# A transformer pair on one core: first stage reordered, function set chosen by hand, attention with turned signs and one compressed item per head

### What is the reference?

```python
def first_block(x, c, ctx, c_ctx, ada_w, ada_b, norm_mix_g, ...):
    silu_c = jax.nn.silu(c)
    silu_cc = jax.nn.silu(c_ctx)[None]
    ...
        mod = jnp.split((silu_c @ ada_w[l] + ada_b[l])[:, None, :], N_MOD, axis=-1)
        mod_c = jnp.split((silu_cc @ ada_w[l] + ada_b[l])[:, None, :], N_MOD, axis=-1)
        ...
        t_ctx = mixer_inputs(modulate(rmsnorm(xc, norm_mix_g[l]), mod_c[0], mod_c[1]), ...)
        t_lat = mixer_inputs(modulate(rmsnorm(x, norm_mix_g[l]), mod[0], mod[1]), ...)
        x = x + mod[2] * mixer_output(t_lat, context_states(t_ctx), rows, *mix_w)
        x = x + mod[5] * peer(modulate(rmsnorm(x, norm_ffn_g[l]), mod[3], mod[4]), *peer_w)
    ...

def second_block(x, rel_bias, ...):          # two layers
    for layer in range(DEPTH_2):
        x = x + 0.5 * swiglu_half(...)
        h = rms_norm(x, mix_norm[layer])
        if layer % 2 == 0:   # MLA heads (rotary norms) and dilated heads
            ...
        else:                # sliding-window heads with sinks, and NSA heads
            ...
        x = x + mixed
        x = x + 0.5 * swiglu_half(...)

# in nsa_mixer: the compressed branch (31 compressed keys), beside a selected and a windowed branch
    logits = jnp.einsum('bsgrd,bcgd->bgrsc', q, k_c) * scale
    logits = jnp.where(cmp_ok, logits, NEG)
    e = jnp.exp(logits - jnp.max(logits, axis=-1, keepdims=True)) * cmp_ok
    p_cmp = e / jnp.maximum(jnp.sum(e, axis=-1, keepdims=True), TINY)
    o_cmp = jnp.einsum('bgrsc,bcgd->bsgrd', p_cmp, v_c)
    ...
    out = gate[..., 0:1] * o_cmp + gate[..., 1:2] * o_slc + gate[..., 2:3] * o_win
```

### What does the change do?

It has three parts, in one kernel.

In the first stage the modulation rows start earlier, with the squares of x and the context spread between them; VectorE adds squares 0 to 6, so that TensorE sums each input in two matmuls instead of eight. The copies of the bias tables go from VectorE to ScalarE, each table is formed one round later, and its one-hot loads wait for other events. The masks of the mixer are loaded here, into another place. The x and context loads are issued by ScalarE's queue. The mixer's first projection waits tile by tile instead of for all 16 tiles.

ScalarE's function set that holds logarithm and exponential is loaded by hand ahead of the norms and attention, and the Silu set ahead of each feed-forward half.

In attention the query gain, bias tables and masks are negated, so the running maximum becomes a minimum and the exponential takes scale -1; the negation by VectorE goes. The gate is the second scalar of the last scaling. The compressed branch has one item for each head and four query tiles (8 items of 124 columns, maximum, sum and scale by tile), in place of 32 items of 31 columns. These compressed items come first for each pair of heads.

```diff
                     dve.wait_ge(s_hi, n + 1)
                     dve.e.tensor_tensor(lo[:, 0:w], raws[n % NRAW][:, 0:w], hi[:, 0:w].bitcast(F32),
                                         ALU.subtract).then_inc(s_lo, 1)
+
+        def act_log_exp(act):
+
+            act.e.preload_act_table_set("natural_log_exp_and_others")
...
         def sp_first(sp):
             sp.e.dma_start(cols, I["cols"]).then_inc(s_cst, 16)
             sp.e.dma_start(cst, I["cst"][:, 0:CST["iota"][0] + 128]).then_inc(s_cst, 16)
-            sp.e.dma_start(xT, I["xT"]).then_inc(s_ldx, 16)
-            sp.e.dma_start(xc, I["ctxT"]).then_inc(s_ldxc, 16)
 
         def pool_first(pool):
             pool.e.dma_start(relx[0:32, :], I["rel"]).then_inc(s_rel, 16)
+            pool.e.dma_start(scanf, I["scanm"]).then_inc(s_msk, 16)
+            pool.e.dma_start(tri, I["tri"]).then_inc(s_msk, 16)
             for i, (name, nh, _, L) in enumerate(TABLES):
                 if i > 1:
-                    pool.wait_ge(s_tbm, last_chunk[i - 2])
+                    pool_table(pool, i - 2)
                 pool.e.dma_start(ohp[i % 2][0:33, 0:L], I["oh_" + name]).then_inc(s_oh[i % 2], 16)
-                pool.wait_ge(s_tbc, last_chunk[i])
-                a = TAB_AT[name]
-                pool.e.dma_start(scr[a:a + nh * L].rearrange("(h l) -> h l", h=nh),
-                                 tb[i % 2][0:nh, 0:L]).then_inc(s_tab, 16)
-                pool.wait_ge(s_tab, 16 * (i + 1))
+            pool_table(pool, 3)
+            pool_table(pool, 4)
+
+        def pool_table(pool, i):
+
+            name, nh, _, L = TABLES[i]
+            pool.wait_ge(s_tbm, last_chunk[i])
+            pool.wait_ge(s_tbc, last_chunk[i])
+            pool.wait_ge(s_tab, 16 * i)
+            a = TAB_AT[name]
+            pool.e.dma_start(scr[a:a + nh * L].rearrange("(h l) -> h l", h=nh), tb[i % 2][0:nh, 0:L]).then_inc(s_tab, 16)
 
         def pe_table(pe, i):
             for j, (t, a, b) in enumerate(chunks):
...
                     pe.e.matmul(banks[5 + j % 2][0:nh, 0:b - a], relx[0:33, c0:c0 + nh], ohp[i % 2][0:33, a:b], start=True,
                                 stop=True).then_inc(s_tbm, 1)
 
+        def act_table(act, i):
+            for j, (t, a, e_) in enumerate(chunks):
+                if t == i:
+                    nh = TABLES[i][1]
+                    act.wait_ge(s_tbm, j + 1)
+                    act.wait_ge(s_tab, 16 * (i - 1))
+                    act.e.activation(tb[i % 2][0:nh, a:e_], banks[5 + j % 2][0:nh, 0:e_ - a], ACTF.Copy).then_inc(s_tbc, 1)
+
+        def pe_first_sum(pe, j):
+            w, r = ((S, rx), (C, rc))[j]
+            pe.wait_ge(s_fadd, 6 * j + 6)
+            pe.e.matmul(banks[j][:, 0:w], ones, r, start=True, stop=False).then_inc(s_fsum, 1)
+            pe.wait_ge(s_fsq, 8 * j + 8)
+            pe.e.matmul(banks[j][:, 0:w], ones, tmp0[3][:, 0:w], start=False, stop=True).then_inc(s_fsum, 1)
+
         def pe_first(pe):
             pe.wait_ge(s_cst, 32)
-            for k in range(16):
-                w = S if k < 8 else C
-                pe.wait_ge(s_fsq, k + 1)
-                pe.e.matmul(banks[k // 8][:, 0:w], ones, tmp0[k % 4][:, 0:w], start=k % 8 == 0,
-                            stop=k % 8 == 7).then_inc(s_fsum, 1)
             pe.wait_ge(s_sil, 3)
             pe.wait_ge(s_set, 1)
-            pe.wait_ge(s_rel, 16)
             for b in range(4):
                 pe.wait_ge(s_row, b - 1)
                 pe_mod_row(pe, b, banks[2 + b % 2])
-                pe_table(pe, b)
-                pe.wait_ge(s_modt, b)
-                pe_mod_turn(pe, b, banks[4])
+                if b:
+                    pe.wait_ge(s_modt, b - 1)
+                    pe_mod_turn(pe, b - 1, banks[4])
+                    pe.wait_ge(s_rel, 16)
+                    pe_table(pe, b - 1)
+                if b % 2:
+                    pe_first_sum(pe, b // 2)
+            pe.wait_ge(s_modt, 3)
+            pe_mod_turn(pe, 3, banks[4])
+            pe_table(pe, 3)
             pe_table(pe, 4)
 
+        def act_first_square(act, j, k):
+            src, w = ((xT, S), (xc, C))[j]
+            act.wait_ge((s_ldx, s_ldxc)[j], 16)
+            if k > 3:
+                act.wait_ge(s_fadd, 6 * j + max(k - 4, 1))
+            act.wait_ge(s_fsum, 2 * j)
+            act.e.activation(tmp0[k % 4][:, 0:w], src[:, k, :], ACTF.Square).then_inc(s_fsq, 1)
+
+        def act_first_rms(act, j):
+            w, r = ((S, rx), (C, rc))[j]
+            act.wait_ge(s_fsum, 2 * j + 2)
+            act.e.activation(r, banks[j][:, 0:w], ACTF.Ln, scale=1.0 / D, bias=eps).then_inc(s_frms, 1)
+            act.wait_ge(s_frms, 2 * j + 1)
+            act.e.activation(r, r, ACTF.Exp, scale=-0.5).then_inc(s_frms, 1)
+
         def act_first(act):
+            act.e.dma_start(xT, I["xT"]).then_inc(s_ldx, 16)
+            act.e.dma_start(xc, I["ctxT"]).then_inc(s_ldxc, 16)
             act.wait_ge(s_cst, 32)
             act.e.activation(silc, col("c", 0, 16), ACTF.Silu).then_inc(s_sil, 1)
             act.wait_ge(s_sil, 1)
             act.e.activation(sil4[:, :, 0:2], sil3, ACTF.Copy).then_inc(s_sil, 1)
+            act.wait_ge(s_lb, 3)
+            act.e.activation(lbt[:, 32:64], lbt[:, 32:64], ACTF.Exp).then_inc(s_lb, 1)
             act_high(act, AHEAD)
             act.wait_ge(s_set, 1)
-            for j, (src, ld, w, r) in enumerate(((xT, s_ldx, S, rx), (xc, s_ldxc, C, rc))):
-                act.wait_ge(ld, 16)
-                for k in range(8):
-                    act.wait_ge(s_fsum, 8 * j + k - 3)
-                    act.e.activation(tmp0[k % 4][:, 0:w], src[:, k, :], ACTF.Square).then_inc(s_fsq, 1)
-                act.wait_ge(s_fsum, 8 * j + 8)
-                act.e.activation(r, banks[j][:, 0:w], ACTF.Ln, scale=1.0 / D, bias=eps).then_inc(s_frms, 1)
-                act.wait_ge(s_frms, 2 * j + 1)
-                act.e.activation(r, r, ACTF.Exp, scale=-0.5).then_inc(s_frms, 1)
             for b in range(4):
                 act_high(act, 4)
+                for k in range(4):
+                    act_first_square(act, b // 2, 4 * (b % 2) + k)
                 act_mod_row(act, b, banks[2 + b % 2])
-            act.wait_ge(s_lb, 3)
-            act.e.activation(lbt[:, 32:64], lbt[:, 32:64], ACTF.Exp).then_inc(s_lb, 1)
+                if b:
+                    act_table(act, b - 1)
+                if b % 2:
+                    act_first_rms(act, b // 2)
+            act_table(act, 3)
+            act_table(act, 4)
             act.wait_ge(s_m1, 2)
             act_normed(act, 0, hl, tmp0, S, [modt[:, k, 0:1] for k in range(KT)])
             act_normed(act, 1, hcl, tmp0, C, [modt[:, k, 1:2] for k in range(KT)])
...
+        def dve_first_add(dve, j, k):
+            w, r = ((S, rx), (C, rc))[j]
+            dve.wait_ge(s_fsq, 8 * j + k + 1)
+            dve.wait_ge(s_fadd, 6 * j + k - 1 if k > 1 else 0)
+            dve.e.tensor_tensor(r, tmp0[0][:, 0:w] if k == 1 else r, tmp0[k % 4][:, 0:w], ALU.add).then_inc(s_fadd, 1)
...
             dve.wait_ge(s_cst, 32)
             dve.e.tensor_tensor(comb[0:4, :], ident[0:4, 0:2], ident[0:4, 2:4], ALU.add)
             dve.e.tensor_tensor(fg1, col("fin_g", 0, 8), col("n1", 0, 8), ALU.mult)
-            for j, (nm, sc) in enumerate((("mq", 96 ** -0.5), ("dq", 0.125), ("sq", 0.125), ("nq", 0.125))):
-                t = dve.e.tensor_scalar(gsc[:, j:j + 1], col(nm), sc, None, ALU.mult)
+            for j, (nm, sc) in enumerate((("mq", -96 ** -0.5), ("dq", -0.125), ("sq", -0.125), ("nq", -0.125))):
+                dve.e.tensor_scalar(gsc[:, j:j + 1], col(nm), sc, None, ALU.mult)
+            t = dve.e.tensor_scalar(nsink, col("sink", 0, 8), -1.0, None, ALU.mult)
             t.then_inc(s_set, 1)
-            dve.wait_ge(s_sil, 2)
-            dve.e.tensor_tensor(sil4[:, :, 2:4], sil3, sil4[:, :, 0:2].bitcast(F32), ALU.subtract).then_inc(s_sil, 1)
-            dve_low(dve, AHEAD)
-            for b in range(5):
-                if b < 4:
-                    dve_low(dve, 4)
-                for j, (t, a, e_) in enumerate(chunks):
-                    if t == b:
-                        nh = TABLES[b][1]
-                        dve.wait_ge(s_tbm, j + 1)
-                        dve.wait_ge(s_tab, 16 * (b - 1))
-                        dve.e.tensor_copy(tb[b % 2][0:nh, a:e_], banks[5 + j % 2][0:nh, 0:e_ - a]).then_inc(s_tbc, 1)
-                if b < 4:
-                    dve_mod_add(dve, b, banks[4])
-            dve_scaled(dve, 0, 8, "mix_g", 4)
             e0, e1 = lbt[:, 32:48], lbt[:, 48:64]
             l0, l1 = col("lbl", 0, 16), col("lbl", 16, 16)
             dve.e.tensor_tensor(lb, l0, l1, ALU.max).then_inc(s_lb, 1)
             dve.wait_ge(s_lb, 1)
             dve.e.tensor_tensor(e0, l0, lb, ALU.subtract).then_inc(s_lb, 1)
             dve.e.tensor_tensor(e1, l1, lb, ALU.subtract).then_inc(s_lb, 1)
+            dve.wait_ge(s_sil, 2)
```

(141 more changed lines are left out.)

10 lines of the change are left out of this document (4 added, 6 removed).

### What did one profiled run look like?

How to read it: one execution, slowest core, us unless ns; L and a number is a source line. 1 busy time by engine, 2 the same in 40 slices (tenths; PEclk the granted TensorE clock), 3 DMA queues, 4 the chain that set the end, 5 groups by cost and what they waited for, 6 DMA issues and landing times.

```text
span 5055.8 us, 57679 instructions
## 1 busy us (share of the span) xinstructions
PE 4739.6 (94%) x23136; PEld 3733.1 (74%) x23136; DVE 2635.7 (52%) x4869; ACT 2005.4 (40%) x2939; POOL 189.5 (4%) x354
## 2 busy tenths in 40 slices
PE   5998888999988899999999999898999999888999
PEld 2886666778877777788888787366888888655887
DVE  4556554445998766654445443443443443377442
ACT  4566444332336532322223422773322332655321
POOL 0000000000000021200000000000000000000000
PEclk8999999999999999999999999997999999978999
DMA  4112122323437865643333223021333233300232
GB/s 142 61 63 93 64 78 95 125 88 111 138 113 195 209 189 190 189 146 121 121 118 103 95 94 100 22 70 36 99 99 93 96 95 97 116 18 22 96 98 81
DMA packets 269659, 528.24 MB, mean 104 GB/s; under 512 B 149117, under 2 KB 149381, under 8 KB 268753
## 3 DMA queue, kind: packets, MB, share of 16 engines
q1 hardware_dynamic: 109872, 393.37, 24.2%
q0 software_dynamic: 28320, 97.63, 5.9%
q10 hardware_dynamic: 131200, 33.55, 3.0%
HBM read 465.96 MB, written 58.52 MB: 104 GB/s over the span
## 4 chain that ended last, share of the span: by engine, by line
PE 85%; DVE 8%; ACT 4%; issue 3%; DMA 1%; SPq 0%; POOL 0%; DVEq 0%; ACTq 0%; POOLq 0%
PE bank L202 26%; PE bank L204 26%; PE bank L203 25%; PE bank L1297 1%; PE bank L1838 1%; DVE arena L1927 1%; PE bank L1865 1%; PE bank L1850 1%; DVE arena L1521 1%; DVE r L192 1%; PE bank L728 1%; DMA gates_dram<-arena 1%; DVE arena L999 1%; PE bank L1752 0%; ACT L1763 0%
## 5 line engine op out<-in xcount | busy, mean ns | idle before, releaser
L202 PE MATMUL bank<-r,r 128*128 128x512 f32 (+2 forms) x5792 | 2274.5, 393 | 63.1 <-DVE r L279 25.5
L204 PE MATMUL bank<-r,r 128*128 128x512 f32 (+2 forms) x5792 | 2262.4, 391 | 0.0
L203 PE MATMUL bank<-r,r 128*128 128x512 f32 (+2 forms) x5792 | 2255.5, 389 | 0.0
L192 DVE TENSOR_TENSOR r<-arena,r 128x1024 fp32r<-128x1024 f32 (+2 forms) x751 | 902.6, 1207 | 1023.1 <-ACT r L182 1022.7
L202 PEld LDWEIGHTS bank<-r,r 128*128 128x128 f32 x5792 | 1099.4, 190 | 313.7 <-issue 50.9
L182 ACT ACTIVATE r<-arena 128x1024 fp32r<-128x1024 f32 (+2 forms) x751 | 776.1, 1040 | 1269.3 <-PE bank L204 1220.3
L203 PEld LDWEIGHTS bank<-r,r 128*128 128x128 f32 x5792 | 1099.3, 190 | 240.3 <-issue 6.0
L204 PEld LDWEIGHTS bank<-r,r 128*128 128x128 f32 x5792 | 1098.0, 190 | 230.9
L1537 DVE SCALAR_TENSOR_TENSOR arena<-bank,arena 128x512 f32<-128x512 f32 x256 | 188.4, 748 | 172.5 <-PE bank L204 172.2
L1390 ACT ACTIVATE r<-arena 128x512 fp32r<-128x512 f32 x128 | 80.9, 632 | 238.0 <-DVE arena L1571 238.0
L1710 DVE TENSOR_TENSOR arena<-arena,bank 128x512 f32<-128x512 f32 x88 | 60.6, 688 | 210.2 <-PE bank L204 204.4
(11 more groups left out here) (312 smaller groups left out, 3468.4 us busy)
## 6 DMA issues: line engine op xcount, KB each, us to landing
arena<-in_pu_dram SPq DMA_DIRECT2D x128, 512.0 KB, 3.6
arena<-in_pv_dram SPq DMA_DIRECT2D x128, 512.0 KB, 3.8
arena<-in_wf_dram SPq DMA_DIRECT2D x64, 512.0 KB, 3.6
gates_dram<-arena ACTq DMA_DIRECT2D x8, 4096.0 KB, 24.2
arena<-gates_dram POOLq DMA_DIRECT2D x128, 256.0 KB, 3.0
arena<-in_ada_w_dram SPq DMA_DIRECT2D x48, 512.0 KB, 4.6
arena<-in_f1g_dram SPq DMA_DIRECT2D x44, 512.0 KB, 3.5
arena<-in_f1u_dram SPq DMA_DIRECT2D x44, 512.0 KB, 3.5
```

Of the source, the lines that this page charges most:

```text
L192: dve.e.tensor_tensor(lo[:, 0:w], raws[n % NRAW][:, 0:w], hi[:, 0:w].bitcast(F32), ALU.subtract).then_inc(s_lo, 1)
L202: pe.e.matmul(o, l[0], r[0], start=start, stop=False)
L203: pe.e.matmul(o, l[0], r[1], start=False, stop=False)
L204: return pe.e.matmul(o, l[1], r[0], start=False, stop=stop)
```

### How fast was the old version?

| | |
|---|---|
| median of three runs | 5060.78 us (5051.84 to 5065.59) |
| profiled execution: own time / span | 5057.59 us / 5055.8 us |
| mean granted TensorE clock | 0.967 |
| PE busy | 4739.6 us (94%) |
| PE weight load busy | 3733.1 us (74%) |
| DVE busy | 2635.7 us (52%) |
| ACT busy | 2005.4 us (40%) |
| chain that ended last | PE 85%, DVE 8%, ACT 4%, issue 3%, DMA 1% |

### Faster or slower?

Faster: a run takes 2.4% less time than it did.

| | before | after |
|---|---|---|
| median | 5063.18 us (4 runs, 5051.84 to 5071.20) | 4938.85 us (4 runs, 4935.31 to 4944.68) |
| span of the profiled execution | 5055.8 us | 4936.7 us |
| PE busy | 4739.6 us | 4693.5 us |
| DVE busy | 2635.7 us | 2588.1 us |
| ACT busy | 2005.4 us | 1880.7 us |

The ratio is 0.9758 (95% interval 0.9743 to 0.9773): 2.4% faster, 124 us between the medians, 119 us between the two traces. The forecast was 4964 us.

What follows compares the result with a forecast made beforehand. TensorE, 94% busy over the whole span, was taken as the bound, so only its idle or lower-clock stretches could be won. Terms 34 + 12 + 8 + 38 + 5 = 97 us gave 4964 us, between 4925 and 5002.

Steps and rivals of the forecast that it cites:

- last attention: Final attention stage: VectorE loses about 60 us, TensorE then bounds; 28 us of idle time and 10 from the clock, 38 us.
- first stage: Kernel start: normalisation starts about 26 us earlier and about 8 us of projection work slips under it, 34 us.
- function set: Per-head norms: 40 loads of 1283 ns before logarithms and as many before exponentials go; 12 us in rotary norms.
- rotary norms without set loads: 80 us stretch of rotary norms: sixteen norms lose 2.57 us each on ScalarE, TensorE becomes the bound; 12 us.
- other norms and root mean squares: Two later norm stages and the root-mean-square steps: together 8 us.
- other attentions: The attentions apart from the final one: 5 us.
- idle term: Final attention: of TensorE's 39 us idle in both stretches, 28 go.
- clock term: Final attention: a denser stream should bring TensorE's clock, 0.78 before, up for 10 us more.
- The strongest way to the other side: Whole kernel: automatic loads undo preloads, reordered start exposes weight stream, compressed items stall TensorE; 5080 us, chance of slower 0.01.

### Why was the prediction right on the whole, and where its sum was short?

The change made the kernel 124 us faster (5063.2 to 4938.9 us), and the main cause is the attention part. With the grouping of the compressed branch, the dropped negation and the fused gate all taken back, the kernel took 5001.6 us, so they are worth 63 us. Most of it lies in the last attention, which fell from 193.5 to 138.1 us, by 55 us. The first stage gave 33 us and the function set 25 us. The forecast named all three and gave 97 us in place of the 119 that the traces show. It stayed inside its range, with one term far too small. The 33 us are a lead read in the traces; of the first stage only the early start of the projection was taken back by itself.

| term | forecast, us | measured, us | how |
|---|---|---|---|
| first stage | 34 | 33 | first context product at 80.2 us instead of 113.0 |
| rotary norms without set loads | 12 | 13 | 67.1 to 54.2 us; 67.0 again with the loads back |
| other norms and root mean squares | 8 | 12 | 25 us for the loads in all, less the 13 |
| last attention | 38 | 55 | 193.5 to 138.1 us |
| other attentions | 5 | 6 | 46.5 to 44.1 and 82.8 to 79.2 us |

**The first stage** was right in its sum by two errors that cancel. The normalisation was to start 26 us earlier. It started 21.7 us earlier (64.2 against 85.9 us); ahead of it VectorE waited 4.0 us for TensorE's matmuls that turn the fourth modulation row. It ended 19.3 us earlier (84.7 against 104.0 us), since ScalarE now copies the last bias table at 67.2 us, in front of the first normalised tile's high part, where VectorE waits 2.6 us. What the projection hides under the normalisation was put at 8 us. By the traces it is 13.5 us (32.8 less 19.3), and with the wait for all tiles put back the kernel lost 11 us.

**The function set.** TensorE was to become the bound of the rotary norms, and did: it is busy for 60.0 of 63 us, with ScalarE down from 71.4 to 30.4. The forecast left out that its clock would rise there from 0.94 to 1.00, so that the same 131 matmuls are busy for 60.0 us instead of 66.0. ScalarE lost 92 loads in all, 118 us of its time, and the kernel without the hand-made loads was only 25 us slower: most of the loads stood where TensorE did not wait for ScalarE. The compiler's own placement does not find the common set. Without the hand-made load it puts one load of 1283 ns before the logarithm and one before the exponential of each norm of a head. The Trainium skill, in "ScalarE: Activation LUTs", section "Table sets: the hidden batching unit", counts a logarithm followed by an exponential as a single load, since one set holds both. The set does hold both, and with the load by hand these norms ran without any. But left to the automatic placement, the run without it shows two loads for each norm.

**The last attention** is the step that failed in size. The forecast said that VectorE would lose about 60 us, that 28 of TensorE's 39 idle us would go, and that the clock would bring 10 more. VectorE lost 43.7 us (155.7 to 112.0): the merged chains are longer than the small ones, for instance 0.28 us against 0.18 for the mask product. The idle time fell by 21.3 us (37.2 to 15.9). TensorE's busy time, for the same 1000 matmuls, fell by 34.1 us (156.3 to 122.2), as the granted clock rose from 0.78 to 0.93, between its levels of 1.2 and 2.4 GHz. The idle term was 7 us too large; the clock term was far too small. By the mean clock alone 25 us are its share (122 us of work at full clock are busy for 131 us at 0.93), and for the other 9 us there is no account. An upper bound for the clock stood in the rows: at a clock of 0.78, busy time times clock is 122 us, so 34 us of TensorE's 156 could come back at full clock. That the measured 34.1 us meet this bound at a clock of only 0.93 is chance. The Trainium skill, in "TensorE: Matmul & The Clock Gate", Part 1, says that activity releases the throttle; the rise of the clock (0.78 to 0.93) beside the smaller idle time (37.2 to 15.9 us) agrees with it in direction. In the changed kernel the clock was 0.70 in the first 34 us of this attention and 1.00 in the 104 us behind them.

**VectorE's busy time was the wrong ruler** for it. With the small compressed items back the stage took 170.6 us, with the negations and gate products back 151.5 us, although VectorE was busy for 128.1 and 130.9 us and TensorE idle for 25.2 and 26.2. The difference is TensorE's busy time for the same matmuls, 145.4 against 125.3 us, at a clock of 0.82 against 0.92. So the two parts pay in different ways. Dropping the negations and gate products won mostly idle time of TensorE (10 of 13 us). Merging the small items won mostly busy time (23 of 32.5 us). A compressed item of 31 columns paid the whole round of semaphores, one-column operations and copies, for one transpose. In the kernel before TensorE was seen idle for 1.40 us ahead of such a transpose. The new order of the items is not the cause: small items in the new order took 165.5 us at a clock of 0.81.

That last kernel, which differs from the changed one in the merge alone, shows where the clock is lost. The eight small items of each pair of heads keep TensorE busy for only 5.6 to 6.1 of 8 us, and right behind them the granted clock is 0.50 for 10 us, in three of the four pairs (in the first it was low before). In the changed kernel, with the items merged, the clock does not fall there. So the merge brings the clock, which two kernels that differ in nothing else show; that the thin stretch of TensorE is what makes it fall is read from the order of events, and no run changed the idle time alone.

**The strongest way to the other side** (5080 us: loads placed automatically behind every hand-made one, a starved start, long grouped chains stalling TensorE) had nothing in it. The norms of the heads have no load left, modulation products start at 20.2 us instead of 36.5, and for the grouped chains' last step TensorE waited 1.2 us in all.

### What carries over to other kernels?

Where a stage passes many small items through several engines, look for the narrow items and the dependent steps of each, and merge them: an operation on four tiles cost little more than on one (0.28 us against 0.18 to 0.19 us for the mask product and the sum). When such a stage also shows a low granted clock, put busy time times (1 - clock) beside the idle time as an upper bound of a gain of its own, since here the gain in busy time was the larger. Find the items behind which the clock falls. Look at which function sets the compiler loads before a logarithm and an exponential that stand together, and load the common set by hand.

### What did the runs show of the hardware?

A change of function set cost ScalarE the load alone. In the first stage of the kernel before, the load follows the logarithm, and the exponential follows the load at once:

```profile
28.69 0.69 ACT L445 ACTIVATE arena<-bank,arena 128x512 f32<-128x512 f32 x1 [1.51 <-PE bank L419]
29.40 1.28 ACT L447 ACT_TABLE_LOAD   x1
30.69 0.63 ACT L447 ACTIVATE arena<-arena 128x512 f32<-128x512 f32 x1
```

From the end of the logarithm (29.38) to the start of the exponential (30.69) it is 1.31 us, of which the load takes 1.28. The Trainium skill, in "ScalarE: Activation LUTs", section "What ACT_TABLE_LOAD costs", adds a drain of about 1.38 us to each switch; none is to be seen here. In the rotary norms' stretch too, 32 loads fewer took 41.0 us off ScalarE's busy time, 1.28 us each.

The x and context loads are now issued from ScalarE's queue at 0.75 and 1.20 us, beside the small constants in place of behind them, and the masks' loads are new in this stage. The second of the constants' two loads took 11.9 us from issue to landing instead of 2.6. No run tells which of the new loads did it. ScalarE's first activation, which waits for that load, started at 13.12 us instead of 3.82:

```profile
13.12 0.22 ACT L478 ACTIVATE arena<-arena 128x16 f32<-128x16 f32 x1 [10.16 <-DMA arena<-in_cst_dram]
```

The first weight tile came later too: ScalarE rounded it at 17.73 us instead of 14.38. All the same the modulation products began at 20.2 us instead of 36.5, because the squares and their sums no longer stand ahead of them.
